# Up units that multiply unnormed activations, split one stage ahead, with the weights rounded on ScalarE

## The edit

- The recurrent mixer's and the attention mixer's last stage (`odd_out`) now multiply h by the norm's gain and split it (tiles 0 to 5) for the feed-forward that follows; the feed-forward stage splits tiles 6 and 7 and starts its first up unit on the unnormed tiles. TensorE's sums stand between tiles 5 and 6 of the first unit, the spread of the root after the first product of the second.
- VectorE multiplies each up unit's PSUM result by the root's row, held in SBUF, into an SBUF buffer (`whole`), and the taps read that buffer.
- In the up units ScalarE in place of VectorE rounds the ring's weights and the activations.
- The modulation's two VectorE sums per up unit (`Modulation.dve_unit`) are moved apart.
- `hold` at the end of the two stages ahead is 8 long instead of 13, and the 15 rows of it at the feed-forward's entry go.
- In the second block's attention, ScalarE rounds the next head's keys in the first of a head's four steps instead of the second, and the turned keys in the second instead of the third.

```diff
@@ -255,6 +255,13 @@
         if nxt:
             self.split_hi(dve, nxt[0], unit.slot, unit.use + 1)
+    def act_unit(self, act, unit):
+        nxt, slot = self.ahead(unit), unit.slot
+        act.wait_ge(self.raw_full[slot], (unit.use + 2) * 16)
+        act.activation(self.rounded(self.ring[:, 1, slot, 0:nxt[0].size]), self.ring[:, 0, slot, 0:nxt[0].size],
+                       ACT.Copy).then_inc(self.hi_done, 1)
@@ -466,7 +474,39 @@
     def tile(self, unit, t):
         return unit.u * self.seg.tiles + t
+    def dve_normed_unit(self, dve, unit):
+        m, last = self.m, unit.u == self.seg.n - 1
+        for tile in range(2 * unit.u - 2, 2 * unit.u):
+            if tile >= 0:
+                self.norm.dve_low(dve, tile)
+            if tile >= 1:
+                self.add_square(dve, tile, unit, 0)
+        for t in range(2):
+            tile = 2 * unit.u + t
+            dve.wait_ge(m.sem("done"), m.count("done", self.done0 + tile + 1))
+            if t:
+                m.dve_unit(dve, unit)
+            dve.tensor_tensor(m.h[:, tile, :], m.psum[:, 2 * unit.slot + t, :], m.h[:, tile, :], ALU.add).then_inc(
+                m.up("freed"), 1)
+    def act_normed_unit(self, act, unit):
+        m = self.m
+        if unit.u == self.seg.n - 1:
+            return
+        for tile in range(2 * unit.u, 2 * unit.u + 2):
+            act.wait_ge(m.sem("freed"), m.count("freed", self.freed0 + tile + 1))
+            self.norm.act_high(act, tile)
+            if tile >= 3:
+                act.wait_ge(m.sem("summed"), m.count("summed", tile - 2))
+            act.activation(self.sq[:, tile % 2, :] if tile else self.acc, m.h[:, tile, :], ACT.Square).then_inc(
+                m.up("square"), 1)
     def dve_unit(self, dve, unit):
+        if self.norm:
+            self.dve_normed_unit(dve, unit)
+            return
         m, tiles = self.m, self.seg.tiles
         dve.wait_ge(m.sem("done"), m.count("done", self.done0 + (unit.u + 1) * tiles))
         m.dve_unit(dve, unit)
...
@@ -553,22 +596,23 @@
-    def __init__(self, m, acc, gain, xh, xl):
+    def __init__(self, m, acc, gain, xh, xl, first=0, row_at=RB_AT, tag="x"):
         self.m, self.acc, self.gain, self.xh, self.xl = m, acc, gain, xh, xl
+        self.first, self.high, self.ready = first, tag + "high", tag + "ready"
         self.mean, self.root = m.small[:, S_MEAN:S_MEAN + NT], m.small[:, S_ROOT:S_ROOT + NT]
         self.tmp, self.half = m.small[:, S_TMP:S_TMP + NT], m.small[:, S_HALF:S_HALF + NT]
-        self.rb = m.at(RB_AT, T)
+        self.rb = m.at(row_at, T)
     def act_high(self, act, k):
         act.activation(self.m.rounded(self.xh[:, k, :]), self.m.h[:, k, :], ACT.Identity,
-                       bias=0.0, scale=col(self.gain, k)).then_inc(self.m.up("xhigh"), 1)
+                       bias=0.0, scale=col(self.gain, k)).then_inc(self.m.up(self.high), 1)
     def dve_low(self, dve, k):
         m = self.m
-        dve.wait_ge(m.sem("xhigh"), m.count("xhigh", k + 1))
+        dve.wait_ge(m.sem(self.high), m.count(self.high, k + 1 - self.first))
         dve.scalar_tensor_tensor(m.rounded(self.xl[:, k, :]), m.h[:, k, :], col(self.gain, k),
                                  m.rounded(self.xh[:, k, :]).bitcast(F32), ALU.mult, ALU.subtract).then_inc(
-                                     m.up("xready"), 1)
+                                     m.up(self.ready), 1)
     def pe_sums(self, pe):
         rstd_pe_sums(self.m, pe, self.acc, NT, 7)
...
 def ffn_stage(m, segs, gain, taps, mod, gained=None):
@@ -657,9 +713,9 @@
     ah, al = m.at(8192, FF_HALF, T), m.at(8192 + FF_HALF * T, FF_HALF, T)
     tmp = m.at(8192 + 2 * FF_HALF * T, 2, 2, T)
     sq_at = 8192 + 2 * FF_HALF * T + 4 * T
-    npe, nact, ndve, npool = norm_stage_parts(m, m.at(ACC_AT, T), gain, xh, xl)
-    up = [Dense(m, s, lambda k: (xh[:, k, :], xl[:, k, :]), i == 0)
-          for i, s in ((0, segs[0]), (2, segs[2]))]
+    acc, whole, sq = m.at(ACC_AT, T), m.at(sq_at, 2, T), tmp[:, 1, :, :]
+    norm = RawNorm(m, acc, gain, xh, xl, first=HELD, row_at=ROW_AT)
+    up = [Dense(m, s, lambda k: (xh[:, k, :], xl[:, k, :])) for s in (segs[0], segs[2])]
     down = [Dense(m, segs[2 * i + 1], lambda k: (ah[:, k, :], al[:, k, :]), made=("actready", i * FF_HALF))
             for i in range(2)]
@@ -685,15 +741,41 @@
             m.walk(sp, segs[2 * half + 1], down_unit)
     def pe(pe):
-        npe(pe)
+        def first_unit(unit):
+            pe.wait_ge(m.lo_done, unit.g + 1)
+            for k in range(KD):
+                if k >= HELD:
+                    pe.wait_ge(m.sem("xready"), m.count("xready", k + 1 - HELD))
+                for t in range(2):
+                    last = m.product(pe, m.psum[:, 2 * unit.slot + t, :], up[0].weights(unit, k, t),
+                                     (xh[:, k, :], xl[:, k, :]), k == 0, k == KD - 1)
+                    if k == KD - 1:
+                        last.then_inc(m.up("done"), 1)
+                if k == HELD - 1:
+                    pe.wait_ge(m.sem("normsummed"), m.count("normsummed", KD - HELD))
+                    norm.pe_sums(pe)
+        def second_unit(unit):
+            pe.wait_ge(m.lo_done, unit.g + 1)
+            for t in range(2):
+                for k in range(KD):
+                    last = m.product(pe, m.psum[:, 2 * unit.slot + t, :], up[0].weights(unit, k, t),
+                                     (xh[:, k, :], xl[:, k, :]), k == 0, k == KD - 1)
+                    if (t, k) == (0, 0):
+                        norm.pe_spread(pe)
+                last.then_inc(m.up("done"), 1)
         for half in range(2):
             f0 = half * per_half
             def up_unit(unit):
+                if half == 0 and isinstance(unit.u, int) and unit.u < 2:
+                    (first_unit, second_unit)[unit.u](unit)
+                    return
                 if not isinstance(unit.u, int) or unit.u >= 2:
                     pe.wait_ge(m.sem("freed"), m.count("freed", f0 + (unit.u - 1) * 2))
-                elif half:
+                else:
                     pe.wait_ge(m.sem("freed"), m.count("freed", f0 - 1 + unit.u))
                 up[half].pe_unit(pe, unit)
@@ -709,64 +791,109 @@
         m.hold(pe, 12 if gained else 7, 5)
     def act(act):
-        nact(act)
+        for k in range(HELD, KD):
+            norm.act_high(act, k)
+        for k in range(HELD, KD):
+            act.activation(sq[:, k - HELD, :], m.h[:, k, :], ACT.Square).then_inc(m.up("normsquare"), 1)
         mod.act_begin(act)
+        norm.act_row(act)
         for half in range(2):
             f0 = half * per_half
             def up_unit(unit):
+                before = half * U + unit.u
                 for t in range(2):
                     c = (unit.u * 2 + (half * 2 * U + t)) * 4
-                    act.wait_ge(m.sem("done"), m.count("done", f0 + unit.u * 2 + (t + 1)))
-                    if t == 0 and not (isinstance(unit.u, int) and half * U + unit.u < 2):
-                        act.wait_ge(m.sem("actready"), m.count("actready", half * U + unit.u - 1))
+                    act.wait_ge(m.sem("freed"), m.count("freed", f0 + unit.u * 2 + (t + 1)))
+                    if t == 0 and not (isinstance(unit.u, int) and before < 2):
+                        act.wait_ge(m.sem("actready"), m.count("actready", before - 1))
                     act.activation(
-                        tmp[:, unit.slot, t, :], m.psum[:, 2 * unit.slot + t, :], ACT.Identity,
+                        tmp[:, unit.slot, t, :], whole[:, t, :], ACT.Identity,
                         bias=col(taps, c + 3), scale=col(taps, c + 2)).then_inc(m.up("tapped", unit.turns), 1)
-                act.wait_ge(m.sem("freed"), m.count("freed", f0 + unit.u * 2 + 1))
+                    if t == 0:
+                        act.wait_ge(m.sem("done"), m.count("done", f0 + unit.u * 2 + 2))
+                        act.wait_ge(m.hi_done, unit.g + 2)
+                        m.act_unit(act, unit)
+                act.wait_ge(m.sem("gtapped"), m.count("gtapped", before + 1))
                 gate = tmp[:, unit.slot, 0, :]
                 act.activation(gate, gate, ACT.Silu).then_inc(m.up("silu", unit.turns), 1)
+                act.wait_ge(m.sem("gated"), m.count("gated", before + 1))
+                act.activation(m.rounded(pick(ah, unit.u)), pick(al, unit.u), ACT.Copy).then_inc(
+                    m.up("acthigh", unit.turns), 1)
             m.walk(act, segs[2 * half], up_unit)
             m.walk(act, segs[2 * half + 1], lambda unit: res[half].act_unit(act, unit))
     def dve(dve):
-        ndve(dve)
+        m.dve_kept(dve)
+        for k in range(HELD, KD):
+            norm.dve_low(dve, k)
+        for k in range(HELD, KD):
+            dve.wait_ge(m.sem("normsquare"), m.count("normsquare", k + 1 - HELD))
+            if k > HELD:
+                dve.wait_ge(m.sem("normsummed"), m.count("normsummed", k - HELD))
```

(65 more changed lines are left out.)

## The program it belongs to

```python
def rmsnorm(x, g):
    xf = x.astype(jnp.float32)
    y = xf * lax.rsqrt(jnp.mean(xf * xf, axis=-1, keepdims=True) + EPS)
    return (y * g.astype(jnp.float32)).astype(x.dtype)

def conv_glu_ffn(x, w_up, conv_w, conv_b, w_down):
    h = causal_depthwise_conv(x @ w_up, conv_w, conv_b)   # 3 taps over time
    gate, val = jnp.split(h, 2, axis=-1)
    return (jax.nn.silu(gate) * val) @ w_down

def _softmax_attend(q, k, v):                             # 8 heads, 512 queries, 768 keys
    s = jnp.einsum('bqhd,bkhd->bhqk', q, k).astype(jnp.float32) * (MLA_QK ** -0.5)
    p = jax.nn.softmax(s, axis=-1).astype(v.dtype)
    return jnp.einsum('bhqk,bkhd->bqhd', p, v)
```

## Where the time went without the edit

| What | Value |
|---|---|
| time, median of 3 | 2708.68 us (2708.23 to 2712.85) |
| the profiled execution | 2706.43 us, its span 2704.4 us |
| TensorE busy | 2591.5 us (96%) |
| VectorE, ScalarE, GpSimd busy | 1629.3 (60%), 638.8 (24%), 1148.9 us (42%) |
| TensorE's granted clock, all 40 slices | 0.9 or more of full speed |
| rounding of 2048 weight columns on VectorE in the up units (L237), mean of one | 1.23 us |
| rounding of an activation tile there (L334), mean of one | 1.29 us |
| GpSimd's low half of 512 weight columns there (L246), mean of one, four to a unit | 1.41 us |
| second block's attention: 32 steps of scores | from 1933.3 to after 2057.3 us |

### One profiled run, no edit

One profiled execution on the slowest core, in us unless ns is written; L12 is line 12 of the kernel. 1 busy time (PEld: TensorE's weight loads), 2 busy tenths in 40 slices (PEclk: granted clock), 3 DMA queues, 4 the chain that ended last, 5 costly groups with the idle time before them and its releaser, 6 DMA issues. The chain is left out here.

```text
span 2704.4 us, 46228 instructions
## 1 busy us (share of the span) xinstructions
PE 2591.5 (96%) x19018; PEld 2176.9 (80%) x19018; DVE 1629.3 (60%) x2499; ACT 638.8 (24%) x1244; POOL 1148.9 (42%) x934
## 2 busy tenths in 40 slices
PE   8999999989899999999999989989899999999998
PEld 6778888878678888888798879876788888788887
DVE  7848848573457847857665566544676426562451
ACT  4212102110332201123543244322354100110000
POOL 3534555445324555433532253212332545454552
PEclk9999999999999999999999999999999999999999
DMA  4224334222023334321101110111111222232222
GB/s 161 94 109 137 122 138 143 91 94 94 16 78 132 131 113 161 112 85 63 42 31 37 71 40 27 34 37 51 52 26 47 94 94 95 76 104 99 94 94 78
DMA packets 51319, 229.73 MB, mean 85 GB/s; under 512 B 5296, under 2 KB 12480, under 8 KB 32576
## 3 DMA queue, kind: packets, MB, share of 16 engines
q1 hardware_dynamic: 51136, 227.10, 24.5%
HBM read 224.91 MB, written 2.17 MB: 84 GB/s over the span
## 5 line engine op out<-in xcount | busy, mean ns | idle before, releaser
L246 POOL TENSOR_TENSOR ring_rounded<-ring,ring_rounded 128x512 fp32r<-128x512 f32 (+2 forms) x711 | 929.0, 1338 | 1089.0 <-DVE ring_rounded L237 1076.4
L293 PE MATMUL psum<-arena_rounded,ring_rounded 128*128 128x512 f32 (+1 forms) x2820 | 1094.4, 388 | 39.9 <-DVE arena_rounded L569 11.8
L294 PE MATMUL psum<-arena_rounded,ring_rounded 128*128 128x512 f32 (+1 forms) x2820 | 1085.3, 385 | 0.0
L295 PE MATMUL psum<-arena_rounded,ring_rounded 128*128 128x512 f32 (+1 forms) x2820 | 1084.7, 385 | 0.0
L293 PEld LDWEIGHTS psum<-arena_rounded,ring_rounded 128*128 128x128 f32 x2820 | 532.5, 189 | 159.5 <-issue 30.5
L295 PEld LDWEIGHTS psum<-arena_rounded,ring_rounded 128*128 128x128 f32 x2820 | 532.5, 189 | 106.7
L294 PEld LDWEIGHTS psum<-arena_rounded,ring_rounded 128*128 128x128 f32 x2820 | 532.7, 189 | 102.8 <-issue 1.0
L237 DVE CAST ring_rounded<-ring 128x2048 fp32r<-128x2048 f32 (+4 forms) x191 | 213.1, 1116 | 637.5 <-PE psum L295 576.1
L723 ACT ACTIVATE arena<-psum,vectors 128x512 f32<-128x512 f32 x88 | 68.5, 781 | 406.6 <-PE psum L295 406.6
L336 DVE TENSOR_TENSOR arena_rounded<-arena,arena_rounded 128x512 fp32r<-128x512 f32 (+1 forms) x111 | 123.4, 1111 | 3.8
L334 DVE CAST arena_rounded<-arena 128x512 fp32r<-128x512 f32 (+1 forms) x111 | 109.1, 982 | 9.2 <-DVE arena L753 1.0
(11 more groups left out here) (411 smaller groups left out, 3097.9 us busy)
## 6 DMA issues: line engine op xcount, KB each, us to landing
ring<-in_w_up SPq DMA_DIRECT2D x44, 1024.0 KB, 4.8
arena<-in_w_mod SPq DMA_DIRECT2D x48, 512.0 KB, 3.5
ring<-in_w_down SPq DMA_DIRECT2D x32, 704.0 KB, 4.1
ring<-in_w_mup SPq DMA_DIRECT2D x16, 1024.0 KB, 4.8
ring<-in_w_mdown SPq DMA_DIRECT2D x16, 1024.0 KB, 4.8
ring<-in_w_gdn SPq DMA_DIRECT2D x12, 1024.0 KB, 4.8
ring<-in_w_lru_in SPq DMA_DIRECT2D x10, 1024.0 KB, 4.8
ring<-in_w_odd_in SPq DMA_DIRECT2D x10, 1024.0 KB, 4.8
```

The costliest lines, as they stand in the source:

```text
L246: last = pool.tensor_tensor(self.rounded(low), raw, self.rounded(high).bitcast(F32), ALU.subtract)
L293: pe.matmul(out, r(wh), r(xh), start=start, stop=False)
L294: pe.matmul(out, r(wh), r(xl), start=False, stop=False)
L295: return pe.matmul(out, r(wl), r(xh), start=False, stop=stop)
```

## Expected

The prediction took TensorE, busy 96% of the span, to bound the kernel; 13 us from feed-forward entries, 6 us from attention and up to 1 us at down units made about 20 us: 2689 us, range 2680 to 2700.

## On the chip

Change in run time: +1.9%.

The changed kernel took 2760.71 us (median of 4 runs, 2752.52 to 2763.53) against 2708.45 us before: ratio 1.0189, 95% interval 1.0167 to 1.0211. It is 52 us slower.

The account below looks back on a forecast made before the run.

Parts of the forecast that it names:

- The entries of the feed-forward stages: TensorE's hole of 11.3 us at each feed-forward start, forecast to shrink by 6.6 us, twice: 13 us.
- The attention's earlier rounding: Attention: keys rounded one step earlier should remove most of TensorE's 9.1 us wait for GpSimd's low halves: 6 us.
- In the steady up units ... I expect nothing there: Up units: VectorE gains two scalings (about 0.69 us each), loses 1.23 and 1.29 us casts; no change in time expected.
- The down units' starts: Start of the feed-forward's down units, forecast to win up to 1 us.
- GpSimd's 5.5 us: Up units: GpSimd's 5.50 us of low halves were claimed to still end within the unit's 10.9 us.
- The way to slower that was named: Up units: late high halves on ScalarE delay GpSimd, 0.8 us in each of 44, adding 35 us; slower had chance 0.03.

## Afterwards

### Why the prediction was wrong

The main cause of the 52 us: in every up unit the changed kernel multiplies the product by the root's row into an SBUF buffer, and VectorE's taps then read two operands from SBUF. Such instructions lose time to GpSimd, which is making the low halves of the weights meanwhile. The product and the second modulation sum, both from SBUF too, lose time in the same way. VectorE's work for a unit grew to 12.30 us, past TensorE's 10.9 us, and VectorE set the pace of the 44 up units. With the scaled tile left in PSUM, and the count and order of the instructions the same, the kernel took 2690.6 us instead of 2760.7 us, a unit 11.08 us. With the SBUF buffer kept but seven eighths of the up units' low halves left out on GpSimd, it took 2699.5 us.

Point by point:

- The entries of the feed-forward stages were forecast to give 6.6 us each, with products starting again 2.5 us after the end of the last one, and sums and spread costing 2.2 us. The step held and gave a little more: 2.1 us by that measure (2.5 us from start to start), 1.6 us for sums and spread, 7.6 us won at each entry, 15 us for the two.
- The attention's earlier rounding was forecast to give 6 us. That held: TensorE's waits for GpSimd there fell from 9.1 to 1.9 us and the stretch became 6.9 us shorter.
- "In the steady up units ... I expect nothing there" is the step that failed. The forecast added the moved instructions (two scalings in, the 1.23 and 1.29 us roundings out) and left the others at their old durations: 9.95 us of VectorE's work in a unit before, 1.38 us in and 2.52 us out, give 8.8 us. Measured were 11.28 us busy. Beside GpSimd the value tile's taps took 1.44 and 1.55 us instead of 0.75 us, the product 1.53 us instead of 1.16 us, and the second modulation sum, whose place had moved into GpSimd's interval, 2.29 us instead of 1.22 us. VectorE falls behind TensorE by 12.30 - 10.9 = 1.4 us a unit, 62 us over the 44. TensorE pays most of it at the start of 30 up units, 40 us more than without a gap, and the rest in the first down units.
- The down units' starts were forecast to give up to 1 us. They cost: TensorE waits 16.3 us in four places for the last activation's low half, because VectorE arrives there late by what it has fallen behind. After each of these waits the granted clock was at its lower level for a while (0.53 over the first products after the first of them, which started 0.43 us apart instead of 0.23 us), which adds 8 us. In the kernel with the PSUM tile these waits were gone.
- GpSimd's 5.5 us were said to end within the unit "still". They became 6.76 us, and they start when VectorE and ScalarE let them: a unit that TensorE ended at 253.5 us has its tile scaled at 256.40, ScalarE rounds the next weights from 258.12 and GpSimd starts at 260.09 us, 6.6 us after TensorE's end.
- The way to slower that was named, ScalarE's late rounding, had the right wait (TensorE on GpSimd) and the wrong cause. With the rounding put first on ScalarE the kernel took 2721.9 us: better by 39 us, but because the product and the modulation sum came clear of GpSimd, with VectorE still busy 57.09 of 60 us. With VectorE rounding the weights again it took 2782.2 us.

The books: from its first product to its last, TensorE took 394.0 and 397.5 us in the two feed-forward stages instead of 360.1 us each, 71 us more. 3 us of that are the sums and spreads, now inside. The other 68 us are 40 us at the starts of up units, 17 us at the four late down units, 8 us of lower clock behind these, and some 3 us of slower restarts after all these gaps. Entries 15 us and attention 7 us won leave 46 us; the two profiled executions differ by 51.6 us, and where the remaining 6 us went was not traced. Leave out the losses and 2708.5 - 22 = 2686 us is near the 2690.6 us of the kernel with the PSUM tile. How the loss in a unit splits between VectorE's waiting for GpSimd and its own greater number of passes is not measured apart.

The Trainium skill states the rule in SBUF — State Buffer, section Who interferes with whom: "A DVE instruction with two SBUF inputs contends with a GpSimd instruction that reads SBUF", through a read interface that the two share, while one with at most one SBUF input (outside the two-port modes) does not. This case's traces agree: 0.75 us beside GpSimd with one operand in PSUM, 1.44 and 1.55 us with both in SBUF, and 1.37 us for 128 columns, of which all but about 0.15 us was waiting. By it, the rows of the kernel before would have warned: there the product, which has two SBUF operands, already took 1.16 us beside GpSimd, where 0.69 us is its length clear of it (in the run with ScalarE's rounding first).

The Trainium skill, VectorE: DVE Perf Modes, section Rules for kernel authors, offers for elementwise work on a matmul's output a copy from PSUM to SBUF where many operations follow. Here, in float32 with a second operand in SBUF and GpSimd at work, the measurement says otherwise: four taps follow, each takes 0.75 us from PSUM, and up to 1.78 us from SBUF.

### What to carry to other kernels

When a change moves an operand from PSUM to SBUF, or an instruction to another place in its round, price it anew by whether GpSimd is reading SBUF at that time and how many of its operands lie in SBUF; adding old durations is not enough where VectorE has under two microseconds of room. A result that VectorE reads several times beside a working GpSimd is best left in PSUM, even scaled in place, as long as the bank can be held. Where a collision can't be avoided, try which instructions it falls on: moving one ScalarE instruction changed this kernel by 39 us without taking away any work.

### What the hardware showed that I had not expected

- A VectorE instruction's length beside GpSimd hardly follows its size: 128 columns with two SBUF operands took 1.37 us, 1024 columns 2.29 us, and 1024 columns apart from GpSimd 1.22 us. The sum of 128 columns ended 0.15 us after the GpSimd piece that was running, the sum of 1024 columns 1.09 us after it: both did almost nothing until the piece in progress was over. One of GpSimd's pieces takes 1.29 us in the median of the kernel before, and 6.76 / 4 = 1.7 us in a unit of the changed kernel.
- Both sides pay. GpSimd's four pieces took 5.49 us where the taps read PSUM and only the product and a sum fell beside the last two of them, 6.76 us in the changed kernel and 7.22 us where all four taps fell beside them.
- Scaling a tile in place in PSUM costs VectorE the same as into SBUF (0.69 us for 128x512 either way), so the PSUM form has no price but the bank's longer hold, and no wait of TensorE for it shows in that trace.
- A wait of 4.1 us on TensorE cost more than itself: the granted clock was at its lower level (0.53 over eight products) right after it, and a product then started every 0.43 us instead of 0.23 us. The waits at the up units, 1.7 us at the longest, had no such thing behind them: from 184 to 320 us the granted clock was 1.00.
